# Decoder step on one core: scan inputs loaded in two halves, two gate tiles computed ahead in parts, norm sums on GpSimd, sigmoid through tanh

## The diff under test

- The u tiles count their copies out in two semaphores; the chunk inputs are loaded back in two halves of the groups, the first ahead of the q tiles' weights, the second ahead of the last q tile's weights. There are 16 loads of half the size instead of 8.
- The first two `gs` tiles (now columns 2 and 3 of the gate) are computed as four halves of 24 matmuls. One comes after the sample bias, one in each of the two groups of index heads, and one under the last copy of the index scores. The loop then starts with half 4, and its last eight steps have 12 tile matmuls each instead of 24. The 32 new keys' index scores are kept for both groups and summed once, in another PSUM bank.
- Top-k rounds of the last prompt block on VectorE move: 8 instead of 4 run before the loop, and 8 instead of 12 in it.
- Each sigmoid of a gate becomes a tanh of half the argument, and a second pass of ScalarE that multiplies by 0.5 and adds 0.5.
- The running sum of squares of the second norm goes from VectorE to GpSimd.

```diff
+            def chunk_inputs_in(half):
+                for k in range(CH):
+                    sp.dma_start(uch[16 * k:16 * k + 16, 16 * half:16 * half + 16, 0:NC],
+                                 scr_u[k, 2 * half:2 * half + 2].rearrange("q (g c) n -> c (q g) n", c=GC)).then_inc(s["u_in"], 16)
+            sp.wait_ge(s["zeroed"], 3)
+            sp.wait_ge(s["u_first_out"], 16 * 4)
+            chunk_inputs_in(0)
             for i in range(3):
                 load_tile("q", i, C_Q)
-            sp.wait_ge(s["u_out"], 16 * 8)
-            sp.wait_ge(s["zeroed"], 2)
+            sp.wait_ge(s["u_out"], 16 * 4)
+            chunk_inputs_in(1)
             load_tile("q", 3, C_Q)
-            for k in range(CH):
-                sp.dma_start(uch[16 * k:16 * k + 16, :, 0:NC], scr_u[k].rearrange("q (g c) n -> c (q g) n", c=GC)).then_inc(s["u_in"], 16)
...
-            pe.wait_ge(s["u_in"], 16 * (CH + NS))
+            pe.wait_ge(s["u_in"], 16 * (2 * CH + NS))
...
+            def early_half(g):
+                i, h = g // 2, g % 2
+                slot = (first_tile["gs"] + i) % 2
+                if h == 0:
+                    pe.wait_ge(s["tile_high"], UQ + i + 1)
+                if g == 1:
+                    pe.wait_ge(s["value_out"], 1)
+                    pe.wait_ge(s["sample_bias_out"], 1)
+                elif g == 2:
+                    pe.wait_ge(s["evac"], EV0 + first_tile["gs"] + 1)
+                for m, (w, act) in enumerate(((slot_high, h_high), (slot_high, hn_low), (slot_low, h_high))):
+                    if m == 2 and h == 0:
+                        pe.wait_ge(s["low_by_pool"], i + 1)
+                    for k in range(DK):
+                        ins = pe.matmul(ps[:, EARLY_BANK[g], 0:HALF], w[slot][:, P * k:P * k + P], act[:, k, h * HALF:(h + 1) * HALF],
+                                        start=(m == 0 and k == 0), stop=(m == 2 and k == DK - 1), skip_group_check=True)
+                ins.then_inc(s["mm_done" if h else "value_mm"], 1)
...
             ins.then_inc(s["sample_small_mm"], 1)
+            early_half(0)
...
                 if both % 2:
                     g = both // 2
+                    early_half(1 + g)
                     pe.wait_ge(s["sample_relu"], g + 1)
                     if g == 0:
                         pe.wait_ge(s["sample_bias_out"], 1)
-                    for k, (c0, c1) in enumerate(cols):
+                    for k, (c0, c1) in enumerate(cols[0:2]):
                         ins = pe.matmul(ps[0:32, 5 + k, 0:c1 - c0], wsel[:, g, :], rls[:, c0:c1], start=(g == 0), stop=(g == 1))
+                    if g:
+                        for k in range(2):
+                            ins = pe.matmul(ps[0:32, 4, 0:32], wsel[:, k, :], rls_new[:, k, :], start=(k == 0), stop=(k == 1))
                     ins.then_inc(s["sample_index"], 1)
-            pe.wait_ge(s["index_stage"], 1)
...
             for x in range(34):
-                if x < 32:
-                    if x % 2 == 0:
-                        p_scores(x)
-                    tile_half(x, 0)
+                if x == 0:
+                    pe.wait_ge(s["value_out"], 2)
+                if x < 32 and x % 2 == 0:
+                    p_scores(x)
+                if x == 0:
+                    early_half(3)
+                    pe.wait_ge(s["index_stage"], 1)
+                if x < 24:
+                    tile_half(x + 4, 0)
+                elif x < 32:
+                    tile_half(28 + (x - 24) // 2, x % 2)
...
-                if x < 32:
-                    tile_half(x, 1)
+                if x < 24:
+                    tile_half(x + 4, 1)
...
+            def sigmoid(dst, src, done):
+                gates[0] += 1
+                act_e.activation(dst, src, ACT.Tanh, scale=0.5).then_inc(s["gate_tanh"], 1)
+                act_e.wait_ge(s["gate_tanh"], gates[0])
+                act_e.activation(dst, dst, ACT.Copy, scale=0.5, bias=0.5).then_inc(done, 1)
...
+            for j in range(1, DK):
+                pool.wait_ge(s["sq_done"], DK + j + 1)
+                if j > 1:
+                    pool.wait_ge(s["sum_done"], DK - 1 + j - 1)
+                pool.tensor_tensor(running[2][:], square_of(2, 0) if j == 1 else running[2][:], square_of(2, j), ALU.add).then_inc(s["sum_done"], 1)
...
-            ROUNDS_BEHIND_PAGES = (0, 0, 2, 2)
+            ROUNDS_BEHIND_PAGES = (0, 0, 3, 4)
...
             dve.sem_inc(s["head_weights_out"], 1)
+            top_round(sc[3])
...
                     top_round(scs)
-                    if x < 24 and x % 2 == 0:
+                    if x < 16 and x % 2 == 0:
                         top_round(sc[3])
...
-                    if i:
-                        add_square(2, i - 1)
...
-                    add_square(2, 5)
...
-                    add_square(2, 6)
-                    add_square(2, 7)
```

More of the change, by code:

```diff
@@ L321, in build @@
         kxT = uv[:, 1, 0:1024].rearrange("p (b n) -> p b n", b=2)
-        rls = big[:, 0:NKEY]
+        rls = big[:, 0:PAST]
+        rls_new = big[:, PAST:PAST + 64].rearrange("p (g n) -> p g n", g=2)
         scs = idxm[0:32, 0:NKEY]
@@ L401, in build @@
             "dve_step", "pool_step", "topk_step",
-            "pool_const", "early_pe", "early_act", "shift_mm", "shift_ev", "s5_scalars", "trig_done",
+            "u_first_out", "early_pe", "early_act", "gate_tanh", "shift_ev", "s5_scalars", "trig_done",
             "prep_done", "input_mats_turned", "input_mats_out", "lag_kernels", "lag_kernels_out",
@@ L444, in build, with half_at @@
         UQ, KV = 16, 8
+        GATE_ORDER = (2, 3, 0, 1, 4, 5, 6, 7)
+        def half_at(x):
+            if x <= 24:
+                return x + 4
+            return 28 + (x - 24) // 2 if x % 2 == 0 else None
         SPLIT = UQ + 16
@@ L609, in mix_low_at @@
             return (k + 1) % DK
+        EARLY_BANK = (7, 7, 7, 1)
         LOGIT_BANK = (2, 3, 6, 7)
@@ L736, in _, with load_gate @@
                 sp.dma_start(rb4[32 * q:32 * q + 32, :], t["rel_bias"]).then_inc(s["sample_const_in"], 16)
[L738 to L742, removed]
+            def load_gate(i):
+                n = first_tile["gs"] + i
+                sp.wait_ge(s["mm_done"], n + (MM0 - 1))
+                sp.dma_start(wslot[:, n % 2, 0:DK * P].rearrange("p (k n) -> p k n", k=DK),
+                             rows("w_in")[:, :, C_GS + P * GATE_ORDER[i]:C_GS + P * GATE_ORDER[i] + P]).then_inc(w_ready[n % 2], 16)
+            load_gate(0)
+            for i0, i1, gate_tile in ((SP_EARLY // 4, SP_EARLY // 4 + 2, 1), (SP_EARLY // 4 + 2, SP_PAGES // 4, None)):
+                with sp.Fori(i0, i1) as i:
+                    for k in range(4):
+                        kidx_page(sp, i * 4 + k)
+                if gate_tile:
+                    load_gate(gate_tile)
             sp.wait_ge(s["rows_out"], KV)
@@ L752, in _ @@
                              fin_t[0:GP, 256 + P * c:384 + P * c]).then_inc(s["res_out"], 16)
-            load("gs", (0, rows("w_in"), C_GS, P), lo=1)
+            for i in range(2, DK):
+                load_gate(i)
             load("glu", (0, rows("w_s5_glu"), 0, P), (4, rows("w_s5_glu"), D, P))
@@ L1016, in _ @@
             pe.sem_inc(s["mm_done"], MM0)
-            pe.wait_ge(s["pool_const"], 1)
+            pe.wait_ge(s["zeroed"], 1)
             pe.wait_ge(s["gain_row_in"], 32)
@@ L1037, in _ @@
                 ins = pe.matmul(ps[0:HEADS, 6 + k, 0:320], relb, ohp[0:NBKT, 320 * k:320 * k + 320], start=True, stop=True)
-            ins.then_inc(s["shift_mm"], 1)
+            ins.then_inc(s["early_pe"], 1)
             norm_sum(1)
@@ L1230, in _ @@
             pe.wait_ge(s["par_in"], 16 * PARAMS + 16)
-            for b, (c0, c1) in enumerate(cols):
-                ins = pe.matmul(ps[:, 5 + b, 0:c1 - c0], rbexp, ohs[:, c0:c1], start=True, stop=True)
+            for dst, (c0, c1) in zip((ps[:, 5, :], ps[:, 6, :], ps[:, 7, HALF:HALF + 32]), cols):
+                ins = pe.matmul(dst, rbexp, ohs[:, c0:c1], start=True, stop=True)
             ins.then_inc(s["sample_small_mm"], 1)
+            early_half(0)
             pe.wait_ge(s["head_weights_out"], 1)
@@ L1288, in tile_half @@
                         pe.wait_ge(s["evac"], EV0 + n - 1)
-                        if i == 0:
-                            pe.wait_ge(s["rhs_high"], HN_SPLIT)
-                            pe.wait_ge(s["rhs_low"], U_SPLIT + HN_SPLIT)
                     else:
                         pe.wait_ge(s["tile_high"], UQ + DK + i + 1)
-                        pe.wait_ge(*((s["value_out"], i) if i else (s["evac"], EV0 + n)))
+                        pe.wait_ge(*((s["value_out"], 2 + i) if i else (s["evac"], EV0 + n)))
                         if i == 0:
@@ L1738, in _ @@
             act_e.dma_start(gain_row, t["g_ffn1"]).then_inc(s["gain_row_in"], 16)
-            act_e.wait_ge(s["pool_const"], 1)
+            act_e.wait_ge(s["zeroed"], 1)
             def x_square(k):
@@ L1764, in _ @@
             root(1)
```

(66 more changed lines are left out.)

## What the kernel has to compute

```python
def _layer(x, attn_fn, s0_re, s0_im, p):
    h = x + 0.5 * _swiglu(_rms_norm(x, p['g_ffn1']), p['w_ffn1_in'], p['w_ffn1_out'])
    hn = _rms_norm(h, p['g_mix'])
    u, q, k, v, qi, ki, wi, gs, ga = _mixer_proj(hn, p['w_in'])
    s5_y, s_re, s_im = _s5_branch(u, s0_re, s0_im, p)      # scan over u, gelu, then a gated projection (GLU)
    att = attn_fn(q, k, v, qi, ki, wi) @ p['w_att_proj']   # indexer scores, top-k, softmax over the chosen keys
    mixed = jax.nn.sigmoid(gs) * s5_y + jax.nn.sigmoid(ga) * att
    h = h + mixed @ p['w_out']
    h = h + 0.5 * _swiglu(_rms_norm(h, p['g_ffn2']), p['w_ffn2_in'], p['w_ffn2_out'])
    return h, k, v, ki, s_re, s_im
```

## Where the time went without the edit

| | |
|---|---|
| time, median of 3 (lowest to highest) | 1368.82 us (1362.64 to 1369.23) |
| the profiled execution's own time / its span | 1363.46 us / 1361.8 us |
| mean granted TensorE clock | 0.989 |
| PE, PEld busy | 1310.3 us (96%), 1248.8 us (92%) |
| DVE, ACT, POOL busy | 841.9 us (62%), 559.3 us (41%), 380.0 us (28%) |
| chain that ended last | PE 89%, DVE 6%, ACT 2%, issue 1%, SPq 1%, DMA 1% |

### One profiled run, no edit

The page is one execution under the profiler, slowest core; times in us unless marked ns, Lnnn a source line. Parts: engine busy times, 40 slices in busy tenths (PEclk is TensorE's granted clock), DMA queues, the critical chain, the costliest instruction groups (busy, mean ns, idle before and its releaser), DMA issues.

```text
span 1361.8 us, 28414 instructions
## 1 busy us (share of the span) xinstructions
PE 1310.3 (96%) x11178; PEld 1248.8 (92%) x11178; DVE 841.9 (62%) x1400; ACT 559.3 (41%) x814; POOL 380.0 (28%) x499
## 2 busy tenths in 40 slices
PE   6999999999999998998999999999989999999996
PEld 5999999999998797986999888789989999999996
DVE  4355545565556467997987542155878558755864
ACT  4424122222224343326877543234645224423444
POOL 4124334457991530202657522200000000000000
PEclk9999999999999899999999999999999999999998
DMA  9758778878424346436221688954355345533431
GB/s 135 213 172 261 243 236 267 265 226 264 127 81 131 56 111 91 105 84 126 78 63 47 205 312 288 311 189 148 107 153 173 109 124 164 179 104 118 127 91 66
DMA packets 248960, 216.25 MB, mean 159 GB/s; under 512 B 32065, under 2 KB 207305, under 8 KB 248858
## 3 DMA queue, kind: packets, MB, share of 16 engines
q1 hardware_dynamic: 207872, 139.03, 35.0%
q0 software_dynamic: 21648, 65.60, 16.1%
q10 hardware_dynamic: 19338, 10.23, 3.4%
HBM read 182.22 MB, written 31.41 MB: 157 GB/s over the span
## 4 chain that ended last, share of the span: by engine, by line
PE 89%; DVE 6%; ACT 2%; issue 1%; SPq 1%; DMA 1%; ACTq 0%; DVEq 0%
PE ps L852 33%; PE ps L946 16%; PE ps L996 10%; PE ps L1429 4%; PE ps L1322 4%; PE ps L1306 4%; PE ps L1139 3%; PE ps L1389 2%; DVE sg L2246 2%; PE ps L830 2%; PE ps L1503 1%; PE ps L1401 1%; PE ps L1087 1%; PE ps L1460 1%; PE ps L1337 1%
## 5 line engine op out<-in xcount | busy, mean ns | idle before, releaser
L2246 DVE TENSOR_TENSOR w_low<-wraw,w_high 128x1024 fp32r<-128x1024 f32 (+1 forms) x121 | 149.7, 1239 | 142.3 <-ACT w_high L1567 126.7
L1567 ACT ACTIVATE w_high<-wraw 128x1024 fp32r<-128x1024 f32 x75 | 79.4, 1060 | 242.9 <-PE ps L852 239.3
L852 PE MATMUL ps<-hn_high,w_high 128*128 128x272 f32 x704 | 146.4, 289 | 2.9 <-DVE w_low L2246 2.9
L852 PE MATMUL ps<-hn_high,w_low 128*128 128x272 f32 x704 | 146.3, 289 | 0.0
L852 PE MATMUL ps<-hn_low,w_high 128*128 128x272 f32 x704 | 145.9, 289 | 0.0
L852 PEld LDWEIGHTS ps<-hn_high,w_high 128*128 128x128 f32 x704 | 111.4, 189 | 3.0 <-issue 3.0
L852 PEld LDWEIGHTS ps<-hn_low,w_high 128*128 128x128 f32 x704 | 111.4, 190 | 0.0
L852 PEld LDWEIGHTS ps<-hn_high,w_low 128*128 128x128 f32 x704 | 110.5, 190 | 0.0
L852 PE MATMUL ps<-act_high,w_high 128*128 128x272 f32 x464 | 96.6, 289 | 2.1 <-DVE sg L2246 1.1
L852 PE MATMUL ps<-act_high,w_low 128*128 128x272 f32 x464 | 95.9, 288 | 0.0
L852 PE MATMUL ps<-act_low,w_high 128*128 128x272 f32 x464 | 95.7, 288 | 0.0
(11 more groups left out here) (459 smaller groups left out, 3177.2 us busy)
## 6 DMA issues: line engine op xcount, KB each, us to landing
wraw<-in_w_ffn_in SPq DMA_DIRECT2D x44, 512.0 KB, 5.5
wraw<-in_w_ffn_out SPq DMA_DIRECT2D x32, 512.0 KB, 4.7
wslot<-in_w_in SPq DMA_DIRECT2D x24, 512.0 KB, 3.9
sums_even<-in_w_ffn_in POOLq DMA_DIRECT2D x44, 256.0 KB, 4.2
scr_w<-sums_even POOLq DMA_DIRECT2D x44, 256.0 KB, 4.1
wfront<-scr_w SPq DMA_DIRECT2D x44, 256.0 KB, 3.4
wraw<-scr_w SPq DMA_DIRECT2D x44, 256.0 KB, 3.3
wfront<-in_w_ffn_in SPq DMA_DIRECT2D x33, 256.0 KB, 3.3
```

What stands on the lines that cost most here:

```text
L852: ins = pe.matmul(ps[:, bank + h, 0:HALF], a[:, k, :], x[:, lo_at(k) if x is x_lo else k, h * HALF:(h + 1) * HALF], start=(k == 0 and a is ...
L1567: act_e.activation(wh[:, j % 2, :, :], wraw[:, j, :, :], ACT.Copy).then_inc(s["hi_done"], 1)
L2246: return dve.tensor_tensor(o, a, b, op)
```

## A guess before measuring

TensorE was taken to bound the kernel almost everywhere. Minus 3.0, minus 4.3, minus 1.3, minus 0.7, plus 2.5 and 0 gave minus 6.8 us, from 1368.8 to 1362.0 us; range 1353.0 to 1370.0 us.

## Measured

The edit saved 0.5% of the run time.

The changed kernel took 1361.49 us (median of 8, 1357.41 to 1364.81) against 1369.68 us for the kernel before (median of 8, 1362.64 to 1373.49), a ratio of 0.995 with a 95% interval of 0.9929 to 0.9971. In a second session the same two kernels gave 1362.59 us (12 executions) and 1366.32 us (23), a ratio of 0.9974 (0.9955 to 0.9994). One of those 23 executions of the kernel before took 1832.7 us at a mean granted clock of 0.651, and the ratio leaves it out. The two intervals overlap; the change is worth 6.8 us by the first ratio and 3.6 us by the second, and the smaller value has to be explained as well as the larger one. The profiled executions, with spans of 1361.8 us before and 1360.2 us after, lie only 1.6 us apart: that of before was among the fastest of its kernel. So the traces are read by stretches, not by their spans.

What follows compares the result with a forecast made beforehand.

Steps and rivals of the forecast that it cites:

- Step one: Ahead of the chunk inputs: TensorE's 4.2 us wait is for the loads of u; halves issued earlier give minus 3.0 us.
- the worst case: First half's loads, queued ahead of the q weights, delay those tiles by 5 us; with costlier light steps, about 1373 us.
- Step two: Around the index heads: gate matmuls fill the relu and index-copy waits, minus 4.3 us idle, about minus 1.3 us from clock.
- Step three: At the second norm's last sum, which held TensorE for 1.1 us: VectorE loses the additions, minus 0.7 us.
- Step four: Last eight loop steps, half the tile matmuls: VectorE may set the pace, about 3.4 us a step; plus 2.5 us.
- The tanh, 0: At the gates: the tanh with its second pass takes ScalarE off nothing that TensorE waits for, 0 us.

## Afterwards

### Why the prediction came out right, though each of its four steps was wrong in part

The prediction was 1362.0 us, 6.8 us below the kernel before, in a range of 1353.0 to 1370.0 us; measured were 1361.49 us and, in a second session, 1362.59 us. The outcome is right, and the size is right by the first session's ratio (0.995, 6.8 us of 1369.68 us); by the second (0.9974, 3.6 us of 1366.32 us) it was nearly twice too large. That the time itself was met within 1 us is in part luck: it was counted from 1368.8 us, the median of three executions, and the 58 later ones of the same kernel have medians of 1366.16 and 1366.32 us, from which the same 6.8 us would have led to about 1359.5 us. Added up over the touched stretches, the first traces of the two kernels differ by 3.4 us and the second ones by 6.7 us, so the traces do not decide between the two sizes either.

**The main cause.** Most of the gain that the runs can assign comes from the wait ahead of the chunk inputs. The loads of u in halves, put alone into the kernel before, gave a ratio of 0.9978 (0.9966 to 0.9991), or 3.0 us. What made TensorE wait was ScalarE's program order. It waited 5.79 us for the weights of the first k tile before it evicted the last q tile, and those weights were late because their load stood behind twelve loads of u in SyncE's queue, from 511.2 to 523.6 us. ScalarE before:

```profile
527.78 1.06 ACT L1793 ACTIVATE slot_high<-wslot 128x1024 fp32r<-128x1024 f32 x1 [5.79 <-DMA wslot<-in_w_in]
528.75 0.61 ACT L1813 ACTIVATE qkT<-ps 128x544 f32<-128x544 f32 x1
```

In the changed kernel the loads of u are through by 517.4 us and the k weights are issued from 520.96 us. ScalarE after, same place:

```profile
524.85 1.05 ACT L1844 ACTIVATE slot_high<-wslot 128x1024 fp32r<-128x1024 f32 x1
528.24 0.62 ACT L1864 ACTIVATE qkT<-ps 128x544 f32<-128x544 f32 x1 [2.34 <-PE ps L1164]
```

The split now comes before TensorE has finished the last q tile, so the eviction starts as soon as there is something to evict. With the q tile's eviction alone put ahead of the split, and the loads of u as they were, the kernel gained the same 3.0 us (0.9978, 0.9963 to 0.9992). The Trainium skill says in "PSUM — Partial Sum Buffer", section "Engine vs sequencer instructions", that the queue of ScalarE is strictly first in, first out; by that rule the ready eviction could not pass the waiting split, and the trace agrees, with 5.79 us of idle time ahead of the split and the eviction right behind it.

**Step one: "TensorE waits for the loads of u", minus 3.0 us.** The number held (3.0 us by time), the reason did not. The wait's own row names ScalarE's eviction (L1813) as releaser, and I set that aside for the DMA that I expected. The data of u was there 2.7 us before it was used: with the eviction moved up, TensorE waited only 1.0 us for it. The step also left out two effects of about 1.4 and 2 us. The q tiles' weights now stand behind the first half in the queue, which makes the tiles 1.4 us later (the last starts 51.8 us behind the first u tile instead of 50.4 us); 5 us had been named as the worst case. And the 4.2 us of waiting had been followed by half clock: the chunk inputs took 5.6 and 6.3 us in the two traces of before, and 4.0 us in every kernel that had no such wait. The granted clock in that stretch, before and then after:

```profile
529.40:535.50 6.10, 5.86 (x128) 5.74 (x128) 0.80 (x1) 2.29 (x7) 0.00 (x0) 0.72 0.01 4
```

```profile
528.90:533.30 4.40, 4.22 (x128) 4.10 (x128) 3.90 (x10) 2.23 (x7) 0.00 (x0) 1.00 0.46 123
```

**Step two: idle time at the index heads filled, minus 4.3 us and minus 1.3 us of clock.** The idle time went as forecast: the waits of 2.8 us for the relu and 1.5 us for the index copy are gone, 4.3 us. The clock's part was put in the wrong place. The 0.92 from 612 to 634 us came from the six matmuls of the sample bias, which stand ahead of the filled waits: they take 3.56 us in the first trace of before and in the first of the changed kernel, where the clock is 0.92 again, and 2.1 us in the six other traces, the second of the unchanged kernel among them. What the filling can save in clock lies behind the waits: of the four traces in which TensorE waited 2.77 us for the relu, three have the six matmuls behind that wait at 3.4 to 3.7 us instead of 1.97 us, and no trace of a kernel with filled waits has it.

The matmuls of the sample bias, first trace of before, then of the changed kernel:

```profile
614.49 3.56 PE L1232 MATMUL ps<-ohs,wslot 128*128 128x512 f32 x6
```

```profile
612.40 3.56 PE L1276 MATMUL ps<-ohs,wslot 128*128 128x512 f32 x6
```

**Step three: the norm sum, minus 0.7 us.** It gave nothing. The 1.1 us wait stands at 433 us, in the first norm that uses that line, and is still 1.1 us after the change; between 940 and 985 us, where the second norm and its moved sums lie, TensorE had no such wait to lose. A row of a whole-span view was given to a stage without a look at where it lies.

**Step four: the light last steps, plus 2.5 us.** They cost 4.6 us: the last ten steps took 41.7 us, four halves of 24 matmuls at 0.133 us, 12.8 us, were taken out, so 28.9 us were due, and 33.5 us were measured in both traces. And the cause is another. The prediction named VectorE's pace of 3.4 us a step. VectorE's work is near that (26.15 us for eight steps, 3.3 us each), but TensorE never waits for it there. It waited once for ScalarE, 1.42 us, at the step where the output of a block is turned, because no tile matmuls lay between the turn and the values any more. ScalarE's eviction of the turned output came late because it stood behind the exp of the running step, which itself had waited for VectorE. TensorE after, around that wait, then ScalarE:

```profile
745.50 0.66 PE L1404 MATMUL ps<-ident_sb,big 128*128 128x128 f32 x4
745.99 0.60 PE L1390 MATMUL ps<-ident_sb,big 128*128 128x128 f32 x4
748.01 1.08 PE L855 MATMUL ps<-kvtok,big 128*128 128x64 f32 x8 [1.42 <-ACT kvtok L2011]
```

```profile
746.08 0.72 ACT L2026 ACTIVATE big<-big,tiny 128x512 f32<-128x512 f32 x1 [2.26 <-DVE tiny L2810]
...
747.28 0.58 ACT L2011 ACTIVATE kvtok<-ps 128x512 f32<-128x512 f32 x1
```

TensorE's clock fell to half behind it, in both traces (0.95 over the last 33.5 us). With the same twelve matmuls laid behind the turn instead of ahead of it, this wait and the low clock are gone, and the stretch takes 31.5 us, while VectorE's work in it stays 26.15 us. TensorE then waits 1.90 us for VectorE ahead of the turn, so it idles as long as before (2.0 against 1.6 us); what is saved is 2.4 us of its busy time, by the clock. In the same session the ratio to the kernel before is 0.9958 (0.9943 to 0.9973) with this shift and 0.9974 (0.9955 to 0.9994) without it: the middles are 2.2 us apart, and the intervals overlap. About 1.3 us of the 4.6 us are neither idle time nor low clock (33.5 us at 0.95 is 1.7 us, by an estimate) and stay unassigned.

**The tanh, 0.** This held. The three ACTIVATE lines of the loop had 32 table loads of 1.28 us each before, 41 us of ScalarE's time, and one after. A kernel with the loads of u in halves, the tanh and the sums on GpSimd, but no gate tile computed ahead, was no faster (0.9982) than one with the loads in halves alone (0.9978). The Trainium skill, "ScalarE: Activation LUTs", section "Table sets: the hidden batching unit", puts tanh in the set of exp and sigmoid in another; the loads that vanish agree with that. ScalarE's time was simply not what TensorE waited for. The loads of one such line before:

```profile
L1952 ACT ACT_TABLE_LOAD x16 | 20.5, 1283 | 0.3
```

**What stays open.** Filling the waits and thinning the loop cancel in the first traces: 4.3 us saved and 4.6 us given back, and 157.2 us before and 157.4 us after over the whole stretch from the sample bias to the first page turn. The second trace of after has 155.7 us there, and the five traces of kernels that compute no gate tile ahead have 157.2 to 159.5 us, so the gate tiles computed ahead are worth some 0 to 4 us; by time they are not told from nothing (0.9974 with them, 0.9982 without, intervals of about 0.002 to each side). Why the first session's ratio was 0.995 is not settled either: its eight executions of before had a median 3.4 and 3.5 us above those of the 23 and 35 later ones, for the same kernel.

### What to carry to other kernels

A wait is released by whoever its row names: before it is put down to a DMA, follow the releaser's own queue back, since an eviction that is ready can stand behind a split that waits for a late load. Work moved out of a full loop to fill idle time elsewhere leaves holes where it lay, and where the remaining work stands decides which wait opens: ahead of the turn left a wait of 1.42 us behind it and half clock, behind the turn left one of 1.90 us ahead of it and full clock. Idle time counted in a fixed window also falls when a wait merely moves out of the window, so the waits themselves have to be compared. And a row of the whole span has to be located in time before it is assigned to a stage.

### What was unexpected of the hardware

The same wait ahead of the same matmuls, near 895 us (2.0 and 2.1 us), was followed by clock 1.00 in one execution of the kernel before and by 0.66 over 10 us in another. Nor does the longer wait have to be the costlier one: in the head loop 1.42 us of waiting was followed by half clock in two traces, and 1.90 us at nearly the same place was not, in one. Such stretches at half clock (1.2 instead of 2.4 GHz) come and go between executions of one kernel and make up a good part of the 6.4 us between its two traces: 0.66 over 10 us alone is 3.4 us, by an estimate. So a change of 3 us needs many executions, or a reading by stretches in which the granted clock is looked at first.
